# Table and x in two transfers, the first weight chunk whole behind them, and another order in the opening of a decoder layer kernel

## Chip, cores and metric

The kernel runs on the eight cores of one Trainium2 chip. Each core computes 64 of the 512 tokens of one decoder layer. The metric is the device time of the slowest core in microseconds (us), so one late core sets it.

## What is computed

```python
h = rms_norm(x, ffn1_norm)
x = x + 0.5 * (silu(h @ w_gate) * (h @ w_up)) @ w_down      # first FFN, 1024 -> 2816 -> 1024
h = rms_norm(x, mix_norm); z = h @ w_in                      # pool group | q | k | v
x = x + concat[rms_norm(pool), rms_norm(attention)] @ w_out
x = x + 0.5 * SwiGLU_2(rms_norm(x))                          # second FFN
x = x + sigmoid(rms_norm(x) @ w_ple_gate) * (p @ w_ple_proj)
```

All of it is float32. The change touches only the opening of the first FFN: the gain `ffn1_norm`, the sum of squares of x for `rms_norm`, and the first products with `w_gate` and `w_up`.

## The kernel before

All weights come as one stream of 160 chunks of 128x1024 float32 (512 KB each), in the order in which they are used. SyncE (SP) issues every load from one queue (L353 to L363) into a ring of buffers; a buffer is loaded again once TensorE (PE) is through with it (`w_used`). The weights of the first 66 chunks are split in two: `hi`, a rounded copy, which ScalarE (ACT) makes (`round_to`, L393 to L401), and `lo`, what rounding left over, which VectorE (DVE) makes by a subtraction (`lo_to`, L581 to L586). The activations are split in the same way: for each of eight 128-row tiles k of x, ACT writes `h[:, k, 0]` = x times gain, rounded (L415), and DVE writes `h[:, k, 1]`, the rest (L590).

PE multiplies each chunk in eight tiles. `hi` of the weights meets both parts of h (128x384, L790), `lo` of the weights meets only the rounded part (128x192, L792). From chunk 3 on the two stand in turn, as pairs. For chunks 0 to 2 they are two passes: eight products with `hi`, then eight with `lo`, so that PE can begin before `lo` is made. The order there is hi of chunk 0, hi of 1, lo of 0, lo of 1, hi of 2, lo of 2. Chunk 3 waits for its `lo`.

Since `rms_norm` divides each token by one number, that number is found beside the products: ACT squares x in two halves (L423), DVE adds the eight tiles down to one in three steps (L602 to L604), and PE sums it over the partitions with a matrix of ones (L832). ACT then takes the reciprocal root (L406, L407), and DVE multiplies the sums of the gate and up products with it (L616). After every second chunk, ACT copies a part of the products out of PSUM (`part_lo`, L431), and DVE adds the rest (L611); from chunk 4 on PE waits for the L611 of the bank pair that it is to use again.

The opening is written by hand. SP issues the gain table (25 KB), half of x (384 KB), the left half of chunk 0 (256 KB), the other half of x, the right half of chunk 0, chunk 1 and so on. ACT rounds the left half of chunk 0 (L418) and DVE the right half (a cast, L597); each of them counts `first_hi` up by one. PE runs 17 products of ones first, which nobody reads (`keep_warm`, L802 to L806; one stands as two instructions in the trace), and one more between the eight products of the first pass, seven in all.

## Time and profile before

| | us |
|---|---|
| median of 3 runs | 275.05 (274.39 to 275.06) |
| the profiled execution | 275.15 |
| its span, on core 6, the slowest | 273.3 |
| spans of the other cores | 269.7 to 271.1 |
| PE busy | 265.2 (97%) |
| DVE busy | 143.7 (53%) |
| ACT busy | 127.5 (47%) |

The span runs from the first to the last instruction of a core; 275.15 - 273.3 = 1.85 us lie around it. "Granted clock" is the share of TensorE's full clock (2.4 GHz) that the chip allowed; at the lower level (1.2 GHz) it is 0.5. A PE that is called busy may still run products that nobody reads, as the products of ones do. Times within the trace count from the start of the span.

### The profile page before, as it was taken

To read this page: it belongs to the slowest core of one execution; us is meant where nothing else is said; L and a number is where in the kernel's file an instruction comes from. 1 tells how busy PE (TensorE), PEld (TensorE's weight loads), DVE (VectorE), ACT (ScalarE), POOL (GpSimd) and SP (SyncE) were. 2 spreads that over 40 slices of the span, in tenths; PEclk is the share of its full clock that TensorE was granted. 3 is DMA by queue.
4 is the path that set the end of the run, shared out by engine and by line. 5 is a ranking of instruction groups with operands and counts; after the bars stand their busy time and mean duration, and the time that the engine had idled before them with its cause. 6 is when DMAs were issued, how large, how long until landed. Compare 5 with 4: busy or idle time off the path is not lost.

```text
span 273.3 us, 4439 instructions; the slowest of 8 cores (269.7 to 273.3 us)
## 1 busy us (share of the span) xinstructions
PE 265.2 (97%) x1819; PEld 218.2 (80%) x1819; DVE 143.7 (53%) x240; ACT 127.5 (47%) x224; POOL 2.9 (1%) x11
## 2 busy tenths in 40 slices
PE   8799999999999999999999999999999999999992
PEld 8799999999999999999999995657533334766672
DVE  0798999989898989885555435362420101000012
ACT  1796777676766667684444133553212110300031
POOL 0000000000000000000000020000000000000000
PEclk9999999999999999999999999999999999999999
DMA  5999999999999999999999999999999999999701
GB/s 97 368 323 354 338 344 349 343 340 343 300 328 336 339 332 345 345 340 344 339 342 348 334 319 345 324 330 327 352 341 345 345 342 334 337 333 329 258 2 38
DMA packets 15187, 85.93 MB, mean 314 GB/s; under 512 B 1856, under 2 KB 2240, under 8 KB 7104
## 3 DMA queue, kind: packets, MB, share of 16 engines
q1 hardware_dynamic: 15168, 85.66, 93.0%
q8 instruction: 14, 0.23, 0.4%
q14 instruction: 5, 0.04, 0.0%
HBM read 85.39 MB, written 0.26 MB: 313 GB/s over the span
## 4 chain that ended last, share of the span: by engine, by line
PE 88%; DVE 4%; DMA 3%; ACT 2%; SPq 1%; issue 0%; DVEq 0%
PE bank L790 35%; PE bank L863 33%; PE bank L792 16%; DMA twice<-in_weights 3%; DVE lo L584 2%; PE bank L797 2%; ACT hi L400 1%; PE bank L965 1%; PE bank L941 0%; DVE gate_up L611 0%; DVE gate_up L616 0%; PE bank L984 0%; PE bank L979 0%; PE bank L974 0%; DVE x_sq L602 0%
## 5 line engine op out<-in xcount | busy, mean ns | idle before, releaser
L790 PE MATMUL bank<-h,hi 128*128 128x384 f32 x352 | 101.7, 365 | 1.5 <-ACT hi L418 1.2
L584 DVE TENSOR_TENSOR lo<-twice,hi 128x1024 fp32r<-128x1024 f32 x66 | 80.1, 1222 | 15.7 <-ACT hi L400 15.4
L792 PE MATMUL bank<-h,lo 128*128 128x192 f32 x352 | 85.5, 253 | 0.0
L400 ACT ACTIVATE hi<-twice 128x1024 fp32r<-128x1024 f32 x65 | 68.0, 1051 | 17.3 <-PE bank L792 16.4
L790 PEld LDWEIGHTS bank<-h,hi 128*128 128x128 f32 x352 | 65.8, 188 | 2.1 <-ACT hi L418 1.4
L792 PEld LDWEIGHTS bank<-h,lo 128*128 128x128 f32 x352 | 65.6, 191 | 0.0
L863 PE MATMUL bank<-twice,h_f 128*64 128x512 f32 (+5 forms) x278 | 53.1, 475 | 0.0
L790 PE MATMUL bank<-act,hi 128*128 128x384 f32 x176 | 51.1, 364 | 0.0
L792 PE MATMUL bank<-act,lo 128*128 128x192 f32 x176 | 44.3, 252 | 0.0
L863 PEld LDWEIGHTS bank<-twice,h_f 128*64 128x64 f32 (+1 forms) x278 | 24.5, 143 | 20.7 <-issue 18.2
L792 PEld LDWEIGHTS bank<-act,lo 128*128 128x128 f32 x176 | 33.6, 191 | 0.0
L790 PEld LDWEIGHTS bank<-act,hi 128*128 128x128 f32 x176 | 33.0, 188 | 0.0
L759 DVE SCALAR_TENSOR_TENSOR act_nat<-bank,stat,gate_s 128x512 f32<-128x512 f32 (+1 forms) x3 | 2.1, 707 | 33.7 <-PE bank L863 33.7
L431 ACT ACTIVATE part_lo<-bank 128x384 f32<-128x384 f32 x22 | 10.7, 486 | 15.2 <-PE bank L792 15.2
L611 DVE TENSOR_TENSOR gate_up<-bank,part_lo 128x384 f32<-128x384 f32 x22 | 12.2, 556 | 7.0 <-ACT part_lo L431 7.0
L863 PE MATMUL bank<-twice,act 128*64 128x256 f32 x128 | 14.9, 380 | 0.0
L616 DVE TENSOR_TENSOR gate_up<-gate_up,rstd 128x384 f32<-128x384 f32 x22 | 12.3, 559 | 3.1
L863 PE MATMUL bank<-raw,h_f 128*64 128x512 f32 (+3 forms) x90 | 13.9, 433 | 0.0
L438 ACT ACTIVATE silu<-gate_up 128x192 f32<-128x192 f32 x22 | 8.0, 364 | 10.5 <-DVE gate_up L616 10.5
L863 PEld LDWEIGHTS bank<-twice,act 128*64 128x64 f32 x128 | 9.1, 137 | 4.7 <-issue 0.2
L554 ACT ACTIVATE gate_s<-bank,stat 128x512 f32<-128x512 f32 (+1 forms) x3 | 2.0, 651 | 21.2 <-PE bank L863 21.2
L804 PE MATMUL bank<-ones 128*128 128x128 f32 x48 | 9.7, 364 | 1.4 <-POOL stat L374 1.1
(139 smaller groups left out, 163.0 us busy)
## 6 DMA issues: line engine op xcount, KB each, us to landing
twice<-in_weights SPq DMA_DIRECT2D x63, 1024.0 KB, 23.1
raw<-in_weights SPq DMA_DIRECT2D x22, 512.0 KB, 15.0
twice<-in_weights SPq DMA_DIRECT2D x11, 512.0 KB, 13.1
x_t<-in_x SPq DMA_DIRECT2D x2, 384.0 KB, 6.8
consts<-in_consts SPq DMA_DIRECT2D x1, 672.0 KB, 36.1
twice<-in_weights SPq DMA_DIRECT2D x2, 256.0 KB, 7.2
out<-x_nat SPq DMA_DIRECT2D x2, 64.0 KB, 2.0
out<-x_nat SPq DMA_DIRECT2D x4, 32.0 KB, 1.9
```

Of the source, the lines that this page charges most:

```text
L400: nc.scalar.activation(hi_slot(c)[:], raw[SLOT[c]], ACT.Copy).then_inc(w_hi_act, 1)
L431: nc.scalar.activation(part_lo[:], psum[:, 2 * b:2 * b + 2, TOK:2 * TOK], ACT.Copy).then_inc(gu_copied, 1)
L438: nc.scalar.activation(silu[:], gate_up[:, 0, :], ACT.Silu).then_inc(silu_done, 1)
L584: nc.vector.tensor_tensor(lo[SLOT[c]][:], raw[SLOT[c]], f32(hi_slot(c)[:]), ALU.subtract)\
L611: link(nc.vector.tensor_tensor(gate_up[:], psum[:, 2 * b:2 * b + 2, 0:TOK], part_lo[:], ALU.add))
L616: nc.vector.tensor_tensor(gate_up[:], gate_up[:], rstd1[:].unsqueeze(1).broadcast_to([P, 2, TOK]), ALU.mult).then_inc(gu_scaled, 1)
L790: ins = nc.tensor.matmul(dst[:, 0:2 * TOK], w[0], x.rearrange("p a t -> p (a t)"), start=first, stop=False)
L792: ins = nc.tensor.matmul(dst[:, 0:TOK], w[1], x[:, 0, :], start=False, stop=last)
L797: return nc.tensor.transpose(dst, src, ident[rows, rows])
L804: nc.tensor.matmul(bank[7][:, 0:P], ones[:], ones[:], start=True, stop=True)
L863: return nc.tensor.matmul(dst, x, raw[SLOT[c]][:, col:col + n], start=first, stop=last)
L965: ins = nc.tensor.matmul(pv[rows, :], v_f[0:keys, n, rows], p[:, two, rows], start=n == 0, stop=n == 1)
```

## The change

Table and x come from one tensor of the host, 56 columns for the table (50 used) and 8x192 for x, into one buffer. SP issues it in two transfers: table and the first half of x (412 KB), then the other half (384 KB). Chunk 0 follows whole, as every other chunk does. ACT makes all eight h tiles, then rounds the left half of chunk 0, squares half of x, rounds chunk 1, squares the other half, rounds chunk 2. DVE makes all eight rests of h, then the cast of the right half, lo of chunks 0 and 1, the first addition of squares, lo of chunk 2, the other two additions. PE runs 20 products of ones and none between the first eight; its order is hi of 0, lo of 0, hi of 1, lo of 1, hi of 2, lo of 2.

```diff
-WARM_UP = 17
+WARM_UP = 20
...
-            sp.dma_start(table[:], table_in).then_inc(table_loaded, 16)
-            sp.dma_start(x_t[:, 0:HALF, :], x_in[:, 0:HALF, :]).then_inc(x_loaded[0], 16)
-            sp.dma_start(raw[0][:, 0:COLS], first_chunk[:, 0:COLS]).then_inc(first_loaded, 16)
-            sp.dma_start(x_t[:, HALF:KD, :], x_in[:, HALF:KD, :]).then_inc(x_loaded[1], 16)
-            sp.dma_start(raw[0][:, COLS:], first_chunk[:, COLS:]).then_inc(raw_loaded[0], 16)
-            for c, n, when in LOADS[1:]:
+            middle = TABLE_ROOM + HALF * TOK
+            sp.dma_start(table_x[:, 0:middle], x_in[:, 0:middle]).then_inc(x_loaded[0], 16)
+            sp.dma_start(table_x[:, middle:], x_in[:, middle:]).then_inc(x_loaded[1], 16)
+            for c, n, when in LOADS:
...
             for part in range(2):
-                round_to(2 + part)
                 cols = slice(part * HALF, (part + 1) * HALF)
                 nc.scalar.activation(x_sq[:, cols, :], x_t[:, cols, :], ACT.Square).then_inc(x_squared, 1)
+                round_to(2 + part)
             round_to(5)
...
             for k in range(KD):
-                if k == HALF + 1:
-                    dve.wait_ge(first_hi, 1)
-                    dve.wait_ge(raw_loaded[0], 16)
-                    nc.vector.tensor_copy(hi[0][:, COLS:], raw[0][:, COLS:]).then_inc(first_hi, 1)
                 dve.wait_ge(h1_hi, k + 1)
                 h_lo(k, GAIN1).then_inc(h1_ready, 1)
-            lo_to(3)
+            dve.wait_ge(raw_loaded[0], 16)
+            nc.vector.tensor_copy(hi[0][:, COLS:], raw[0][:, COLS:]).then_inc(last_hi, 1)
+            lo_to(2)
             dve.wait_ge(x_squared, 2)
             link(nc.vector.tensor_tensor(x_sq[:, 0:4, :], x_sq[:, 0:4, :], x_sq[:, 4:8, :], ALU.add))
+            lo_to(3)
             link(nc.vector.tensor_tensor(x_sq[:, 0:2, :], x_sq[:, 0:2, :], x_sq[:, 2:4, :], ALU.add))
...
-                        pe.wait_ge(first_hi, k // HALF + 1)
+                        if k % HALF == 0:
+                            pe.wait_ge((first_hi, last_hi)[k // HALF], 1)
                         pe.wait_ge(h1_ready, k + 1)
-                        if k:
-                            keep_warm(1)
...
-            gate_up_pass(0, 0)
-            pe.wait_ge(w_hi_act, 1)
-            gate_up_pass(1, 0)
-            for c in range(2):
+            for c in range(HI_FIRST):
+                if c:
+                    pe.wait_ge(w_hi_act, c)
+                gate_up_pass(c, 0)
                 wait_chunk(c)
                 gate_up_pass(c, 1)
-            pe.wait_ge(w_hi_act, 2)
-            gate_up_pass(2, 0)
-            wait_chunk(2)
-            gate_up_pass(2, 1)
```

ScalarE's instructions from its start to chunk 2, before. In all listings of this kind the numbers behind `hi`, `lo` and `twice` (the ring's buffers of two chunks) only tell buffers apart: `hi_126` and `lo_70` are chunk 0, `hi_127` and `lo_71` chunk 1, and so on.

```order
L415 ACTIVATE h<-x_t,table 128x192 [waits x_loaded0,table_loaded]
L415 ACTIVATE h<-x_t,table 128x192 x3
L418 ACTIVATE hi_126<-twice_53 128x512 [waits first_loaded]
L415 ACTIVATE h<-x_t,table 128x192 [waits x_loaded1]
L415 ACTIVATE h<-x_t,table 128x192 x3
L400 ACTIVATE hi_127<-twice_53 128x1024 [waits raw_loaded1]
L423 ACTIVATE x_sq<-x_t 128x768
L400 ACTIVATE hi_128<-twice_54 128x1024 [waits raw_loaded2]
L423 ACTIVATE x_sq<-x_t 128x768
L400 ACTIVATE hi_129<-twice_54 128x1024 [waits raw_loaded3]
```

The same place on ScalarE now; here all numbers are one higher (`hi_127` is chunk 0, `hi_128` chunk 1):

```order
L412 ACTIVATE h<-table_x 128x192 [waits x_loaded0]
L412 ACTIVATE h<-table_x 128x192 x3
L412 ACTIVATE h<-table_x 128x192 [waits x_loaded1]
L412 ACTIVATE h<-table_x 128x192 x3
L414 ACTIVATE hi_127<-twice_54 128x512 [waits raw_loaded0]
L418 ACTIVATE x_sq<-table_x 128x768
L398 ACTIVATE hi_128<-twice_54 128x1024 [waits raw_loaded1]
L418 ACTIVATE x_sq<-table_x 128x768
L398 ACTIVATE hi_129<-twice_55 128x1024 [waits raw_loaded2]
L398 ACTIVATE hi_130<-twice_55 128x1024 [waits raw_loaded3]
```

Each square moved ahead of a rounding, and the rounding of chunk 0 behind all of h. VectorE from its start to chunk 4, before:

```order
L590 SCALAR_TENSOR_TENSOR h<-x_t,table,h 128x192 [waits h1_hi] x5
L597 CAST hi_126<-twice_53 128x512 [waits raw_loaded0,first_hi]
L590 SCALAR_TENSOR_TENSOR h<-x_t,table,h 128x192 [waits h1_hi] x3
L584 TENSOR_TENSOR lo_70<-twice_53,hi_126 128x1024 [waits first_hi]
L584 TENSOR_TENSOR lo_71<-twice_53,hi_127 128x1024 [waits w_hi_act]
L584 TENSOR_TENSOR lo_72<-twice_54,hi_128 128x1024 [waits w_hi_act]
L602 TENSOR_TENSOR x_sq<-x_sq 128x768 [waits x_squared]
L603 TENSOR_TENSOR x_sq<-x_sq 128x384 [waits dve_chain]
L604 TENSOR_TENSOR sq_sum<-x_sq 128x192 [waits dve_chain]
L584 TENSOR_TENSOR lo_73<-twice_54,hi_129 128x1024 [waits w_hi_act]
L584 TENSOR_TENSOR lo_74<-twice_55,hi_130 128x1024 [waits w_hi_act]
```

And VectorE now:

```order
L590 SCALAR_TENSOR_TENSOR h<-table_x,h 128x192 [waits h1_hi] x8
L597 CAST hi_127<-twice_54 128x512 [waits raw_loaded0]
L584 TENSOR_TENSOR lo_71<-twice_54,hi_127 128x1024 [waits last_hi,first_hi]
L584 TENSOR_TENSOR lo_72<-twice_54,hi_128 128x1024 [waits w_hi_act]
L600 TENSOR_TENSOR x_sq<-x_sq 128x768 [waits x_squared]
L584 TENSOR_TENSOR lo_73<-twice_55,hi_129 128x1024 [waits w_hi_act,dve_chain]
L602 TENSOR_TENSOR x_sq<-x_sq 128x384
L603 TENSOR_TENSOR sq_sum<-x_sq 128x192 [waits dve_chain]
L584 TENSOR_TENSOR lo_74<-twice_55,hi_130 128x1024 [waits w_hi_act]
L584 TENSOR_TENSOR lo_75<-twice_56,hi_131 128x1024 [waits w_hi_act]
```

The cast stands behind the eight rests of h, and lo of chunk 2 went between the first and second addition. TensorE from its start to the sum over partitions, now:

```order
L803 MATMUL bank<-ones 128x128 [waits memsets]
L803 MATMUL bank<-ones 128x128 x19
L789 MATMUL bank<-h,hi_127 128x384 [waits h1_ready,first_hi]
L789 MATMUL bank<-h,hi_127 128x384 [waits h1_ready] x3
L789 MATMUL bank<-h,hi_127 128x384 [waits h1_ready,last_hi]
L789 MATMUL bank<-h,hi_127 128x384 [waits h1_ready] x3
L791 MATMUL bank<-h,lo_71 128x192 [waits w_lo_dve]
L791 MATMUL bank<-h,lo_71 128x192 x7
L789 MATMUL bank<-h,hi_128 128x384 [waits w_hi_act]
L789 MATMUL bank<-h,hi_128 128x384 x7
L791 MATMUL bank<-h,lo_72 128x192 [waits w_lo_dve]
```

Before, its first pass was eight times one product of `hi_126` with a product of ones between, and lo of chunk 0 stood behind hi of chunk 1.

## Rows read from the trace of the kernel before

**Rows 1.** The page: PE's busy time, and DMA and its rate in 40 slices.

```profile
PE 265.2 (97%) x1819; PEld 218.2 (80%) x1819; DVE 143.7 (53%) x240; ACT 127.5 (47%) x224; POOL 2.9 (1%) x11
...
GB/s 97 368 323 354 338 344 349 343 340 343 300 328 336 339 332 345 345 340 344 339 342 348 334 319 345 324 330 327 352 341 345 345 342 334 337 333 329 258 2 38
```

**Rows 2.** Spans and granted clock of the cores.

```profile
core 2: 271.1 us, clock 0.990
...
core 6: 273.3 us, clock 1.000
```

**Rows 3.** Stretch 30 to 60, core 0 above, core 6 below; (x) counts instructions.

```profile
30.00:60.00 30.00, 30.00 (x213) 30.00 (x213) 28.49 (x44) 21.61 (x36) 0.00 (x0) 1.00 1.00 338
...
30.00:60.00 30.00, 30.00 (x209) 30.00 (x208) 28.12 (x43) 21.15 (x36) 0.00 (x0) 1.00 0.99 344
```

**Rows 4.** PE's weight loads by time, core 6: start, us, what, [idle before].

```profile
26.27 0.19 PEld L790 LDWEIGHTS bank<-h,hi 128*128 128x128 f32 x1 [0.54 <-issue]
```

**Rows 5.** DVE by time, core 6; a merged row's us covers all its instructions.

```profile
7.73 1.45 DVE L590 SCALAR_TENSOR_TENSOR h<-x_t,table,h 128x192 fp32r<-128x192 f32 x4 [7.73 <-ACT h L415]
...
12.04 3.69 DVE L584 TENSOR_TENSOR lo<-twice,hi 128x1024 fp32r<-128x1024 f32 x3
15.65 0.95 DVE L602 TENSOR_TENSOR x_sq<-x_sq 128x768 f32<-128x768 f32 x1
...
17.50 2.35 DVE L584 TENSOR_TENSOR lo<-twice,hi 128x1024 fp32r<-128x1024 f32 x2
...
24.94 2.35 DVE L584 TENSOR_TENSOR lo<-twice,hi 128x1024 fp32r<-128x1024 f32 x2
```

**Rows 6.** ACT by time, core 6.

```profile
7.24 1.49 ACT L415 ACTIVATE h<-x_t,table 128x192 fp32r<-128x192 f32 x4 [5.22 <-DMA x_t<-in_x]
8.63 0.61 ACT L418 ACTIVATE hi<-twice 128x512 fp32r<-128x512 f32 x1
9.85 1.49 ACT L415 ACTIVATE h<-x_t,table 128x192 fp32r<-128x192 f32 x4 [0.60 <-DMA x_t<-in_x]
...
12.69 0.83 ACT L423 ACTIVATE x_sq<-x_t 128x768 f32<-128x768 f32 x1
13.43 1.04 ACT L400 ACTIVATE hi<-twice 128x1024 fp32r<-128x1024 f32 x1
```

**Rows 7.** SP's issues by time, core 6.

```profile
0.74 0.39 SPq L354 DMA_DIRECT2D table<-in_table  x1
1.18 0.42 SPq L355 DMA_DIRECT2D x_t<-in_x  x1
1.64 0.43 SPq L356 DMA_DIRECT2D twice<-in_weights  x1
...
2.59 0.43 SPq L358 DMA_DIRECT2D twice<-in_weights  x1
```

**Rows 8.** DMA issues, core 6, from 2.0 to 2.15 and from 3.0 to 3.2: us to landing.

```profile
twice<-in_weights SPq DMA_DIRECT2D x1, 256.0 KB, 6.3
...
twice<-in_weights SPq DMA_DIRECT2D x1, 512.0 KB, 8.6
twice<-in_weights SPq DMA_DIRECT2D x1, 256.0 KB, 8.0
```

**Rows 9.** PE by time, core 6.

```profile
1.11 6.96 PE L804 MATMUL bank<-ones 128*128 128x128 f32 x34 [1.11 <-POOL stat L374]
9.30 0.44 PE L790 MATMUL bank<-h,hi 128*128 128x384 f32 x1 [1.22 <-ACT hi L418]
...
16.12 1.59 PE L790 MATMUL bank<-h,hi 128*128 128x384 f32 x8
...
18.41 0.51 PE L832 MATMUL bank<-sq_sum,ones 128*128 128x192 f32 x2
```

**Rows 10.** Stretches 9 to 12 and 12 to 15 on core 2; the third number from the end is the granted clock.

```profile
9.00:12.00 3.00, 2.47 (x11) 2.47 (x12) 1.62 (x5) 2.21 (x6) 0.00 (x0) 0.65 1.03 368
12.00:15.00 3.00, 3.00 (x18) 3.00 (x17) 2.85 (x4) 3.00 (x4) 0.00 (x0) 0.78 1.01 333
```

More of the change, by code:

```diff
@@ L121 @@
 TABLE = SINK + QP
+TABLE_ROOM = 56
 K_MASK = 0
@@ L132, with layer @@
 HALO, LATER, OWNS = slice(0, P), slice(OWN, OWN + P), slice(P, TOK)
-def layer(nc, weights, x_in, table_in, consts_in, out):
+def layer(nc, weights, x_in, consts_in, out):
     es = ExitStack()
@@ L142, in sem @@
             return es.enter_context(nc.semaphore(name))
-        table = sb("table", [P, TABLE])
         ones = sb("ones", [P, P])
@@ L168, in layer @@
         sq_sum, rstd1 = at("sq_sum", [P, TOK], sums_at), at("rstd1", [P, TOK], sums_at)
+        table_at = region(TABLE_ROOM)
         x_at, h_at = region(KD * TOK), region(2 * KD * TOK)
+        table_x = at("table_x", [P, TABLE_ROOM + KD * TOK], table_at)
+        table, x_t = table_x[:, 0:TABLE], table_x[:, TABLE_ROOM:].rearrange("p (k t) -> p k t", k=KD)
         s_at, act_at, hi_at = region(6 * TOK), region(NF * 2 * TOK), region(HI_SLOTS * CHUNK)
@@ L239, in layer @@
         x_loaded = [sem(f"x_loaded{i}") for i in range(2)]
-        table_loaded, consts_loaded = sem("table_loaded"), sem("consts_loaded")
+        consts_loaded = sem("consts_loaded")
         memsets, mask_rounded = sem("memsets"), sem("mask_rounded")
@@ L243, in layer @@
         h1_hi, h1_ready = sem("h1_hi"), sem("h1_ready")
-        first_loaded, first_hi = sem("first_loaded"), sem("first_hi")
+        first_hi, last_hi = sem("first_hi"), sem("last_hi")
         x_squared, sq_summed, stat1_done, rstd1_ready = (
@@ L410, in _ @@
             act.preload_act_table_set("natural_log_exp_and_others")
-            act.wait_ge(table_loaded, 16)
-            for part in range(2):
-                act.wait_ge(x_loaded[part], 16)
-                for k in range(part * HALF, (part + 1) * HALF):
-                    nc.scalar.activation(h[:, k, 0, :], x_t[:, k, :], ACT.Copy, scale=gain(GAIN1 + k)).then_inc(h1_hi, 1)
-                if part == 0:
-                    act.wait_ge(first_loaded, 16)
-                    nc.scalar.activation(hi[0][:, 0:COLS], raw[0][:, 0:COLS], ACT.Copy).then_inc(first_hi, 1)
+            for k in range(KD):
+                if k % HALF == 0:
+                    act.wait_ge(x_loaded[k // HALF], 16)
+                nc.scalar.activation(h[:, k, 0, :], x_t[:, k, :], ACT.Copy, scale=gain(GAIN1 + k)).then_inc(h1_hi, 1)
+            act.wait_ge(raw_loaded[0], 16)
+            nc.scalar.activation(hi[0][:, 0:COLS], raw[0][:, 0:COLS], ACT.Copy).then_inc(first_hi, 1)
             rounded[0] = 1
             for part in range(2):
-                round_to(2 + part)
                 cols = slice(part * HALF, (part + 1) * HALF)
                 nc.scalar.activation(x_sq[:, cols, :], x_t[:, cols, :], ACT.Square).then_inc(x_squared, 1)
+                round_to(2 + part)
             round_to(5)
@@ L582, in lo_to @@
                 for c in range(split[0], min(n, C_MIX)):
-                    dve.wait_ge(*((w_hi_act, c) if c else (first_hi, 2)))
+                    if c:
+                        dve.wait_ge(w_hi_act, c)
+                    else:
+                        dve.wait_ge(first_hi, 1)
+                        dve.wait_ge(last_hi, 1)
                     nc.vector.tensor_tensor(lo[SLOT[c]][:], raw[SLOT[c]], f32(hi_slot(c)[:]), ALU.subtract)\
@@ L1194 @@
     weights = weight_stream(a)
+    table = small_table(a)
     eye = np.eye(P, dtype=np.float32)
@@ L1197 @@
         "in_weights": weights,
-        "in_table": small_table(a),
     }
@@ L1208 @@
             **shared,
-            "in_x": np.ascontiguousarray(local.reshape(TOK, KD, P).transpose(2, 1, 0)),
+            "in_x": np.concatenate([table, np.zeros((P, TABLE_ROOM - TABLE), np.float32),
+                                    local.reshape(TOK, KD, P).transpose(2, 1, 0).reshape(P, -1)], 1),
             "in_consts": np.concatenate([
@@ L1217, in dram @@
         return nc.dram_tensor(name, v.shape, F32, kind="ExternalInput").ap()
-    ins = [dram(n) for n in ("in_weights", "in_x", "in_table", "in_consts")]
+    ins = [dram(n) for n in ("in_weights", "in_x", "in_consts")]
     out = nc.dram_tensor("out", [OWN, D], F32, kind="ExternalOutput").ap()
```

4 lines of the change are left out of this document (2 added, 2 removed).

## The prediction

> **What bounds the kernel now.** First the page: TensorE (PE) is busy 97% of the span, and the DMA rate holds at some 340 GB/s up to slice 38 of 40 and then falls to almost nothing [rows 1]. The weights are all in about 257 us after the start, so the end is not set by the loads but by PE, which still works some 10 us longer. Then the cores: the slowest is core 6 with 273.3 us, though its granted clock is 1.000, while core 2, the next, takes 271.1 us at 0.990 [rows 2]. Counting instructions in one stretch in which PE never idles shows why: core 0 gets through 213 products in 30 us, core 6 through 209 [rows 3]. Core 6 goes 1.9% slower with the same code and the same clock, over the whole first FFN of about 140 us: 2.6 us, the whole distance to the other cores. I call this the slow pace; its cause is not in the trace.
>
> The change touches the first 20 us only, so the question is where the opening hands over to this unbroken stretch. Going forward from the opening, the last time core 6's PE waits is at 26.27, for 0.54 us [rows 4]. It is the first product of chunk 6, and it waits for that chunk's lo: VectorE (DVE) starts it at 24.94 with one behind it, and the two take 2.35, so the first ends at about 26.2 [rows 5]. DVE has had hardly a gap since 12.04. So **DVE's chain, from the first lo to the lo of chunk 6, sets the start of the PE-bound stretch**, and whatever it gains or loses moves all that follows. PE itself has 0.54 us of cover.
>
> **The first part, the loads.** On core 6 the first half of x is there at 7.2 (ScalarE, ACT, starts on it at 7.24 [rows 6]). The left half of chunk 0 lands 1.64 + 6.3 = 7.9 [rows 7, 8], the other half of x at 9.8 [rows 6], the right half of chunk 0 at 2.59 + 8.0 = 10.6 [rows 7, 8]. The change has two effects:
> - The second half of x no longer stands behind 256 KB of chunk 0. Those took 7.9 - 7.2 = 0.7 us, so it lands at 9.1.
> - Chunk 0 complete has the same bytes ahead of it as before, 10.6, but the queue starts on x when the table was issued, at 0.74 instead of 1.18 [rows 7]. If everything shifts with it, all landings come s = 0.44 us earlier. If the early transfers are held up by something other than their issue (384 KB took 6.0 us to land, far more than its bytes need at the later 340 GB/s), s may be 0; with fewer and longer pieces it may be 0.55. I take s = 0.35, nearer to the issue's own 0.44, since all landings follow from a queue that runs without a gap.
>
> **The second part, ACT and DVE up to chunk 3.** ACT needs 1.49 us for four h tiles [rows 6], so it is through with h at 9.1 + 1.5 = 10.6 - s, just when chunk 0 is there. Then it rounds the left half (0.61), squares (12.69 to 13.43, 0.74), and rounds chunk 1 (1.04) [rows 6]: hi of chunk 1 stands at 10.6 + 0.61 + 0.74 + 1.04 = 13.0 - s. DVE ends its eight rests of h 1.9 us after ACT begins the last four (7.24 to 7.73 + 1.45 [rows 5, 6]), at 11.0 - s, makes the cast and lo of chunk 0 by about 12.6 - s, and so waits for hi of chunk 1. From 13.0 on it has no gap: lo of chunk 1, 1.15; lo of chunk 2, 1.15; the three additions, 15.65 to 17.50, 1.85 [rows 5]. The second square is done by 13.8 - s and hi of chunk 2 by 14.8 - s, ahead of their users, the first addition at 14.15 and lo of chunk 2 at 15.1 (the addition is 0.95 of the 1.85). DVE reaches lo of chunk 3 at 13.0 + 1.15 + 1.15 + 1.85 = 17.15 - s. Before it was 17.50. **The gain is 0.35 + s, so 0.7 us with s = 0.35.** It ends at 0.35 with s = 0, and a wait that I overlook between DVE and ACT (each hand-over costs up to 0.1) could take another 0.15, so the bounds are 0.2 and 0.9. Spreading the squares by itself gains nothing on DVE: the same instructions stand there, only the first addition now fills time behind lo of 1 instead of standing behind lo of 2.
>
> From lo of chunk 3 to the lo of chunk 6 the order on ACT and DVE is the same as before, and the 8.8 us in between stay.
>
> **The third part, PE.** Before, it began the first pass at 9.30 [rows 9], with seven products of ones in it. Now it begins when the left half is rounded, 10.6 + 0.61 + 0.06 = 11.3 - s, with no product of ones between. One chunk in two passes takes 18.41 - 16.12 = 2.29 us [rows 9], three of them 6.9, the sum over partitions 0.36: chunk 3 starts at 18.6 - s, and three chunks of eight pairs at 0.29 each (6.96) bring it to chunk 6 at 25.5 - s. DVE has the lo ready at 26.27 - 0.35 - s = 25.9 - s. So PE still waits, 0.4 us, and the later start of its first pass costs nothing as long as that cover is there. The three more products of ones at the beginning (0.41 us each: 6.96 over 17 [rows 9]) end at 9.3, ahead of 11.3 - s, and are free. The lost 7 products of ones (0.4 us each) are no gain of their own: their place was in time in which PE would have waited for DVE.
>
> **The fourth part, the rest.** The loads of the late stages run on some 10 us ahead of PE at the end [rows 1], so a PE that is 0.7 us earlier finds its chunks. All else is the same code.
>
> **Sum.** 275.15 for the profiled execution, less 0.7, gives 274.45; the median shown is 0.10 under that execution, so 274.35. I forecast 274.4, that is -0.25%. A measurement of this kernel can tell about 0.3% (0.8 us) from no change, so my own forecast lies within it.
>
> **Rival 1, the clock (the slower side).** PE's real work now starts later and the time between the products of ones and the first pass grows: on core 6 from 1.2 [rows 9] to 11.0 - 9.3 = 1.7 us. Core 2 shows what such a wait can lead to: its granted clock was 0.65 from 9 to 12 and 0.78 from 12 to 15 [rows 10], part of each stretch at 1.2 instead of 2.4 GHz. That loses 0.35 x 3 + 0.22 x 3 = 1.7 us of work at full speed. Before, a part of it fell on products of ones and the rest on the 0.54 cover; now only 0.4 us cover it: +1.3. It decides only where it hits the core with the slow pace, since the others have over 2 us to spare: 274.4 + 1.3 = 275.7, from 1.1 us of loss on slower than before. For it: the longer gap. Against it: one core of eight lost its clock before, core 6 did not. The Trainium skill, page "TensorE: Matmul & The Clock Gate", section "What's actually happening", gives an idle engine the lower clock and a busy one the higher; by that rule alone every core with the longer gap would start low, and the time would be that of this rival. Core 6, with its gap of 1.2 us and a clock of 1.000 [rows 2, 9], did not follow it.
>
> **Rival 2, no core at the slow pace.** The slow pace is on one core of eight after its last wait. If that is a throw after each wait and no core gets it, the slowest core is that of core 2's kind: 271.1 + 1.85 - 0.7 = 272.3. Against it: all three runs shown and the profiled one lie at 274.4 to 275.2, as if it always hit one.
>
> **Rival 3, the loads don't move.** s is 0 and the hand-overs eat half of the 0.35: 275.0, no change. For it: the first 384 KB took 6.0 us from issue to landing, so the issue time was hardly what held them.
>
> **Rival 4, more than I think.** The early transfers profit from longer pieces beyond s = 0.55, or PE's wait at chunk 6 goes: 273.7 to 274.2.
>
> **How the numbers follow.** Forecast (274.2 to 274.9) 0.56; rival 1 (275.2 to 276.1) 0.14; rival 2 0.10; rival 3 (274.9 to 275.2) 0.11; rival 4 0.09. Faster by over 0.3% means below 274.2: rivals 2 and 4 and 0.08 of the forecast's lower edge, 0.27. Slower means above 275.9: about half of rival 1, 0.07, and 0.03 for what I don't see, 0.10. Within: 0.63. The range leaves out rival 2 and the top of rival 1: 273.7 to 275.7.
>
> **What would show it.** In the trace after: x's second half should land at 8.6 to 9.1 and chunk 0 at 10.1 to 10.6 on core 6; lo of chunk 3 should start on DVE at 16.7 to 17.2; PE should still wait at the first product of chunk 6, 0.2 to 0.5 us, and go on at 25.4 to 25.9. One core should have 209 products in 30 us of the first FFN. I am wrong if chunk 0 lands no earlier than before, if PE's first pass shows a granted clock under 1 on the slowest core, or if PE waits for lo of chunks 0 to 2.

## The result, and the profile after

| | before | changed |
|---|---|---|
| median of 17 runs each, us | 275.05 (272.21 to 275.51) | 273.49 (271.18 to 274.12) |
| profiled execution, us | 275.15 | 273.41 |
| its span (slowest core), us | 273.3 (core 6) | 271.6 (core 5) |

The ratio is 0.9947, 95% interval 0.9923 to 0.9971: faster by 0.53%, 1.56 us. The forecast was 0.65 us faster, and its range ended at 273.7, so the time fell outside on the fast side. Ratios and counts here and below leave out executions in which the cores of a die ran much slower at a lower clock throughout, as happens to either kernel.

The page of the changed kernel, with the lines that answer to [rows 1] and its two issues for table and x (KB each, us to landing):

```profile
PE 263.2 (97%) x1811; PEld 216.5 (80%) x1811; DVE 143.9 (53%) x240; ACT 127.9 (47%) x224; POOL 2.8 (1%) x11
...
GB/s 170 318 326 347 338 345 329 352 332 340 343 335 326 300 339 346 339 335 350 344 332 349 341 341 308 319 352 335 339 340 340 339 350 345 330 322 322 319 36 39
...
table_x<-in_x SPq DMA_DIRECT2D x1, 412.0 KB, 3.3
table_x<-in_x SPq DMA_DIRECT2D x1, 384.0 KB, 5.3
```

The first slice (6.8 us) moved 170 GB/s where it had moved 97. The first half of x, now with the table in it, took 3.3 us to land. From the second slice on the rate is what it was. The cores, where [rows 2] stood:

```profile
core 3: 269.0 us, clock 0.997
core 4: 269.1 us, clock 1.000
core 5: 271.6 us, clock 1.000
core 6: 269.4 us, clock 0.996
core 7: 271.5 us, clock 0.999
```

Two cores are slow this time, again at full clock, and again by the pace. The stretch from 30 to 60, core 0 above and core 5 below, where [rows 3] stood:

```profile
30.00:60.00 30.00, 30.00 (x213) 30.00 (x212) 28.41 (x45) 21.40 (x36) 0.00 (x0) 1.00 1.00 339
...
30.00:60.00 30.00, 30.00 (x209) 30.00 (x208) 27.89 (x43) 20.90 (x35) 0.00 (x0) 1.00 0.99 338
```

209 against 213 products, the numbers of before. Then ACT of core 5 by time (start, us, what, [idle before, releaser]), where [rows 6] stood:

```profile
4.04 1.50 ACT L412 ACTIVATE h<-table_x 128x192 fp32r<-128x192 f32 x4 [2.03 <-DMA table_x<-in_x]
6.51 1.50 ACT L412 ACTIVATE h<-table_x 128x192 fp32r<-128x192 f32 x4 [0.97 <-DMA table_x<-in_x]
8.92 0.63 ACT L414 ACTIVATE hi<-twice 128x512 fp32r<-128x512 f32 x1 [0.91 <-DMA twice<-in_weights]
9.46 0.83 ACT L418 ACTIVATE x_sq<-table_x 128x768 f32<-128x768 f32 x1
10.62 1.06 ACT L398 ACTIVATE hi<-twice 128x1024 fp32r<-128x1024 f32 x1 [0.33 <-DMA twice<-in_weights]
```

Every transfer is there far earlier than I had it: x's second half at 6.5 (forecast 8.75), chunk 0 at 8.9 (forecast 10.25). ACT is through with h by 8.0 and waits 0.91 us for chunk 0. The first square then ends before chunk 1 is there, and ACT waits another 0.33: **chunk 1's landing, not ACT's own work, now sets when hi of chunk 1 is ready**. DVE and PE's weight loads on the same core, where [rows 5] and [rows 4] stood:

```profile
11.71 1.23 DVE L584 TENSOR_TENSOR lo<-twice,hi 128x1024 fp32r<-128x1024 f32 x1 [0.90 <-ACT hi L398]
12.85 0.95 DVE L600 TENSOR_TENSOR x_sq<-x_sq 128x768 f32<-128x768 f32 x1
13.84 1.23 DVE L584 TENSOR_TENSOR lo<-twice,hi 128x1024 fp32r<-128x1024 f32 x1
14.99 0.55 DVE L602 TENSOR_TENSOR x_sq<-x_sq 128x384 f32<-128x384 f32 x1
15.57 0.36 DVE L603 TENSOR_TENSOR sq_sum<-x_sq 128x192 f32<-128x192 f32 x1
15.85 2.35 DVE L584 TENSOR_TENSOR lo<-twice,hi 128x1024 fp32r<-128x1024 f32 x2
```

```profile
24.63 0.19 PEld L789 LDWEIGHTS bank<-h,hi 128*128 128x128 f32 x1 [0.54 <-issue]
```

DVE has no gap from 11.71 on and reaches lo of chunk 3 at 15.85 (17.50 before, 1.65 earlier). PE goes on at chunk 6 at 24.63 (26.27 before, 1.64 earlier), after the same wait of 0.54. The span is 1.7 shorter. So the gain arises wholly ahead of lo of chunk 3 and passes unchanged to the end. The medians over the eight cores say the same: lo of chunk 3 starts at 17.51 before and 15.91 after, and PE's stretch of chunk 6 at 26.31 and 24.71.

One rule holds within 0.1 us on all sixteen cores of the two traces: **span = start of chunk 6 + 244.3 us, or + 247.0 where the pace is slow** (290 ns instead of 284 for a pair of products). The experiments below are read with it.

### The profile page after: what moved, and what is told of

It reads as the page before. It is cut to its first block, busy times and chain, and to the rows that moved or that the text cites. A ratio compares the mean times of both kernels' runs of the same rounds, so it can differ in the third digit from the quotient of the medians.

```text
span 271.6 us, 4415 instructions; the slowest of 8 cores (268.9 to 271.6 us)
## 1 busy us (share of the span) xinstructions
PE 263.2 (97%) x1811; PEld 216.5 (80%) x1811; DVE 143.9 (53%) x240; ACT 127.9 (47%) x224; POOL 2.8 (1%) x11
## 4 chain that ended last, share of the span: by engine, by line
PE 88%; DVE 5%; DMA 3%; ACT 1%; SPq 0%; issue 0%; DVEq 0%
PE bank L789 36%; PE bank L857 33%; PE bank L791 16%; DMA twice<-in_weights 3%; DVE lo L584 3%; PE bank L796 2%; PE bank L959 1%; PE bank L935 0%; ACT hi L398 0%; DVE gate_up L610 0%; DVE gate_up L615 0%; PE bank L978 0%; PE bank L973 0%; PE bank L968 0%; DVE x_sq L600 0%
## 5 line engine op out<-in xcount | busy, mean ns | idle before, releaser
L789 PE MATMUL bank<-h,hi 128*128 128x384 f32 x352 | 100.2, 363 | 2.1 <-ACT hi L414 1.7
L584 DVE TENSOR_TENSOR lo<-twice,hi 128x1024 fp32r<-128x1024 f32 x66 | 80.3, 1222 | 16.7 <-ACT hi L398 16.3
L398 ACT ACTIVATE hi<-twice 128x1024 fp32r<-128x1024 f32 x65 | 68.1, 1053 | 18.1 <-PE bank L791 16.4
L857 PEld LDWEIGHTS bank<-raw,h_f 128*64 128x64 f32 x90 | 5.9, 137 | 6.2 <-issue 5.6
## 6 DMA issues: line engine op xcount, KB each, us to landing
raw<-in_weights SPq DMA_DIRECT2D x22, 512.0 KB, 18.1
```

Source lines behind the costliest of these rows:

```text
L398: nc.scalar.activation(hi_slot(c)[:], raw[SLOT[c]], ACT.Copy).then_inc(w_hi_act, 1)
L584: nc.vector.tensor_tensor(lo[SLOT[c]][:], raw[SLOT[c]], f32(hi_slot(c)[:]), ALU.subtract)\
L789: ins = nc.tensor.matmul(dst[:, 0:2 * TOK], w[0], x.rearrange("p a t -> p (a t)"), start=first, stop=False)
L857: return nc.tensor.matmul(dst, x, raw[SLOT[c]][:, col:col + n], start=first, stop=last)
```

## The experiments

They ran in five groups on four chips, none of them known to be the one above. Ratios are against the kernel before on the same chip, with 95% intervals. "Chunk 0", "chunk 1" are landings; "lo 3" is the start of lo of chunk 3 on DVE and "chunk 6" that of PE's first product with chunk 6. All these are medians over the eight cores of one profiled execution. In the table of each group the rows share a chip. Executions with the same loads on the same chip differ in these medians by up to 0.25 us at chunk 0 and 0.4 at chunk 1, so smaller differences say nothing. "Low clock" means a core whose mean granted clock is under 0.9935.

### Parts of the change apart

**table_apart** keeps the changed kernel, but moves the table in a transfer of its own ahead of x.

```diff
-sp.dma_start(table_x[:, 0:middle], x_in[:, 0:middle]).then_inc(x_loaded[0], 16)
+sp.dma_start(table_x[:, 0:TABLE], x_in[:, 0:TABLE]).then_inc(table_loaded, 16)
+sp.dma_start(table_x[:, TABLE_ROOM:middle], x_in[:, TABLE_ROOM:middle]).then_inc(x_loaded[0], 16)
...
+act.wait_ge(table_loaded, 16)
```

> The changed kernel with one thing undone: the table (128 pieces of 200 B) goes in a transfer of its own ahead of x, into the same buffer and from the same host tensor. Theory T, the table's transfer held up the queue's start: then the first half of x lands late again, at 5.5 to 7 us on the median core instead of 4.5, chunk 0 at about 10 instead of 8.8, and the kernel is over 1 us slower than the changed one, 274.6 to 275. Rival H, the halves of chunk 0 with their 2 KB pieces held it up: then only the issue moves, everything lands 0.44 us later, chunk 0 at 9.2, and the time is 273.5 to 274. Rival L, the host layout (rows of 6368 B instead of 6144 B) made it faster: as H here, no loss beyond 0.44.

**chunk0_halves** moves chunk 0 in two transfers of 256 KB, both behind x.

```diff
+sp.dma_start(raw[0][:, 0:COLS], first_chunk[:, 0:COLS]).then_inc(first_loaded, 16)
+sp.dma_start(raw[0][:, COLS:], first_chunk[:, COLS:]).then_inc(raw_loaded[0], 16)
-for c, n, when in LOADS:
+for c, n, when in LOADS[1:]:
...
-act.wait_ge(raw_loaded[0], 16)
+act.wait_ge(first_loaded, 16)
```

> The changed kernel with one thing undone: chunk 0 goes in two transfers of 256 KB, left and right half, both behind x; ACT waits for the left half only. Theory T (table): x lands as in the changed kernel (4.5 and 6.6 us on the median core), chunk 0 complete at 8.8 to 9.2, the time 273.3 to 273.8. Rival H (2 KB pieces of the halves slow the opening): chunk 0 complete at 9.8 or later, chunk 1 at 11.5 or later, the time 274.3 or more.

**loads_only** has the changed kernel's transfers with the old orders: each square behind its rounding, the additions behind lo of chunk 2, PE's passes hi 0, hi 1, lo 0, lo 1, and the 17 products of ones with seven more between.

```diff
-WARM_UP = 20
+WARM_UP = 17
...
-lo_to(2)
+lo_to(3)
 dve.wait_ge(x_squared, 2)
 link(nc.vector.tensor_tensor(x_sq[:, 0:4, :], ...))
-lo_to(3)
...
```

> The kernel before with the transfers of the changed one and only what they force (chunk 0 is rounded behind all of h, the cast behind all rests of h); squares, additions, TensorE's order, 17 products of ones and the seven between the first products as before. If all of the gain is the loads: DVE's chain starts when chunk 0 is there (8.8) plus its cast and rounding, and lo of chunk 3 starts at 15.9 to 16.2 against 17.5 before; time 273.3 to 273.8, as the changed kernel. If the spread order carries part of the gain, 274 to 274.7.

**order_only** is the reverse: the five old transfers, and the changed kernel's orders on ACT, DVE and PE with its 20 products of ones.

> The kernel before with its five transfers (table, half of x, left half of chunk 0, half of x, right half), but every order of the changed one (squares ahead of the roundings, additions spread, TensorE hi and lo in turn, 20 products of ones and none between). My prediction's working without its load terms gives about nothing: chunk 0 complete at 10.4, ACT through with h at 11.3, so hi of chunk 1 at 13.7 and lo of chunk 3 at 17.85 against 17.5: 0.2 to 0.4 us slower than before, 275.2 to 275.5. If the spread is worth something by itself, it is under 274.7.

| kernel | x half 1 | x half 2 | chunk 0 | chunk 1 | lo 3 | chunk 6 | ratio |
|---|---|---|---|---|---|---|---|
| table_apart | 6.06 | 7.68 | 10.07 | 11.70 | 16.95 | 26.2 | 0.9982 (0.9944 to 1.0020) |
| chunk0_halves | 4.56 | 7.28 | 9.91 | 11.10 | 16.35 | 25.21 | 0.9986 (0.9956 to 1.0016) |
| loads_only | 4.56 | 7.20 | 9.24 | 11.12 | 16.98 | 26.26 | 0.9986 (0.9961 to 1.0011) |
| order_only | 6.02 | 10.22 | 10.96 | 12.12 | 18.1 | 27.92 | 1.0008 (0.9985 to 1.0031) |

No ratio tells its kernel from no change, so none of these runs gives a part's share of the time; the landings separate better. order_only has the old transfers and loads_only the new ones: chunk 0 lands 10.96 - 9.24 = 1.72 us apart, chunk 1 12.12 - 11.12 = 1.00. Two things each delay chunk 0: the table's own transfer by 10.07 - 9.24 = 0.83 us, and the cut of chunk 0 in two by 9.91 - 9.24 = 0.67, with the same bytes ahead. The table's transfer costs chunk 1 0.58. The cut costs it nothing (11.10 against 11.12), and lo 3 of chunk0_halves (16.35) is within the spread of the changed kernel's in the groups below (15.99 to 16.3). Since hi of chunk 1 waits for chunk 1's landing, **the table's transfer matters to the rest and the cut of chunk 0 does not**. ACT's rows of table_apart (core 3) and then of loads_only (core 3) show it:

```profile
8.24 1.49 ACT L414 ACTIVATE h<-table_x 128x192 fp32r<-128x192 f32 x4 [0.65 <-DMA table_x<-in_x]
10.08 0.63 ACT L416 ACTIVATE hi<-twice 128x512 fp32r<-128x512 f32 x1 [0.34 <-DMA twice<-in_weights]
```

```profile
6.79 1.49 ACT L412 ACTIVATE h<-table_x 128x192 fp32r<-128x192 f32 x4 [1.00 <-DMA table_x<-in_x]
9.30 0.63 ACT L414 ACTIVATE hi<-twice 128x512 fp32r<-128x512 f32 x1 [1.02 <-DMA twice<-in_weights]
11.28 1.06 ACT L398 ACTIVATE hi<-twice 128x1024 fp32r<-128x1024 f32 x1 [1.35 <-DMA twice<-in_weights]
```

The early loads alone bring lo 3 to 16.98, only some 0.5 us ahead of the 17.51 of before (17.3 and 17.6 in two more traces of it on another chip): the old orders don't use them. loads_only also has a low clock on 50 of 96 cores, and chunk 6 begins no earlier than before (26.26 against 26.31). The new orders alone bring lo 3 0.6 us and chunk 6 1.6 us later: with chunk 0's right half late and no work between, PE's first pass began at 11.8 to 13.1, and the clock was low on 57 of 88 cores. Cores 0 and 2 of order_only from 12 to 15 us (the third number from the end is the granted clock):

```profile
12.00:15.00 3.00, 3.00 (x20) 2.74 (x21) 2.77 (x4) 3.00 (x4) 0.00 (x0) 1.00 0.98 313
...
12.00:15.00 3.00, 3.00 (x10) 3.00 (x11) 2.78 (x4) 3.00 (x4) 0.00 (x0) 0.50 0.99 332
```

10 products against 20 in the same time, with a granted clock of 0.50, the lower of the two levels (1.2 GHz): rival 1's mechanism. It did not happen in the recorded trace of the changed kernel, whose eight cores were all granted 1.00 from 9 to 15 us. That order_only is no slower than before in spite of it may lie in the pace (not shown beyond this trace): none of its eight traced cores had the slow pace, and the slowest took 272.9 us, where before a core at the slow pace took 273.3.

### The orders, with the new loads

**after_again** is the changed kernel on the second chip.

> The changed kernel once more, beside the others of this set on one chip. It should repeat: chunk 0 there at 8.6 to 9.2 us on the median core, lo of chunk 3 on DVE at 15.8 to 16.3, PE at chunk 6 at 24.6 to 25.1, and 273.2 to 274.0 us. The landings of two executions can differ by some 0.4 us.

**squares_back** puts the squares and additions back in their old places.

```diff
-    nc.scalar.activation(x_sq[:, cols, :], x_t[:, cols, :], ACT.Square).then_inc(x_squared, 1)
     round_to(2 + part)
+    nc.scalar.activation(x_sq[:, cols, :], x_t[:, cols, :], ACT.Square).then_inc(x_squared, 1)
...
-lo_to(2)
+lo_to(3)
 dve.wait_ge(x_squared, 2)
 link(nc.vector.tensor_tensor(x_sq[:, 0:4, :], ...))
-lo_to(3)
```

> The changed kernel with the squares behind the roundings of chunks 1 and 2 again on ACT, and all three additions behind lo of chunk 2 on DVE. Theory S (the spread order carries part of the gain, now that the loads are early): hi of chunk 1 is bound by its landing (10.7) either way, so lo of chunk 3 starts within 0.2 us of the changed kernel's, and the time is the same within 0.3 us. Rival: it starts earlier, since lo of chunk 1 no longer waits for a square ahead of hi of chunk 1, 0.3 us faster. Rival: ACT's square between hi of 1 and hi of 2 makes lo of chunk 2 late as it did before (hi of 2 at 13.5 to 13.7) and DVE idles about 0.8 us: 0.5 us slower or more.

**pe_order_back** gives PE its old order of passes.

```diff
-for c in range(HI_FIRST):
-    if c:
-        pe.wait_ge(w_hi_act, c)
-    gate_up_pass(c, 0)
-    wait_chunk(c)
-    gate_up_pass(c, 1)
+gate_up_pass(0, 0)
+pe.wait_ge(w_hi_act, 1)
+gate_up_pass(1, 0)
+for c in range(2):
+    wait_chunk(c)
+    gate_up_pass(c, 1)
+...
```

> The changed kernel with TensorE's order hi of 0, hi of 1, lo of 0, lo of 1 as before, nothing else. If the order of the passes only matters through the clock: PE now waits for hi of chunk 1 (landing 10.7 plus rounding 1.05, so until 11.8) with nothing to do after hi of chunk 0, from about 10.9 on; cores whose granted clock falls in the opening go from under one in ten to four in ten or more, and these start chunk 6 over 1 us late. The median time is then 274.2 to 274.8. If the order doesn't matter, 273.2 to 274.0 and clocks as in the changed kernel.

**table_and_tile** loads the table with the first of x's tiles, and the other three of the first half in a transfer of their own.

```diff
+first = TABLE_ROOM + TOK
+sp.dma_start(table_x[:, 0:first], x_in[:, 0:first]).then_inc(table_loaded, 16)
-sp.dma_start(table_x[:, 0:middle], x_in[:, 0:middle]).then_inc(x_loaded[0], 16)
+sp.dma_start(table_x[:, first:middle], x_in[:, first:middle]).then_inc(x_loaded[0], 16)
...
```

> The changed kernel with its first transfer in two: table and the first tile of x (128 pieces of 992 B), then the three other tiles of the first half (pieces of 2304 B). It tells why the table's own transfer of 200 B pieces costs 1.3 us at the arrival of chunk 0. Theory P (the small pieces): x's first half lands at 4.6 to 5.2 and chunk 0 at 9.0 to 9.4, at most 0.5 later than in the changed kernel, 273.3 to 274.1. Rival N (one more transfer at the head of the queue, whatever it carries): the first half lands at 6 or later, chunk 0 at 9.8 or later, 274.3 to 275.

| kernel | chunk 0 | chunk 1 | lo 1 | lo 3 | chunk 6 | ratio |
|---|---|---|---|---|---|---|
| after_again | 9.09 | 11.05 | | 16.3 | 25.27 | one comparable run: 273.85 us |
| squares_back | | | 12.15 | 16.89 | 25.69 | 0.9973 (0.9947 to 1.0000) |
| pe_order_back | | | | 16.13 | 24.97 | 0.9961 (0.9940 to 0.9983) |
| table_and_tile | 9.73 | 11.26 | | | | 0.9967 (0.9939 to 0.9995) |

With the squares back, lo 3 is 0.6 to 0.8 us later than in pe_order_back and after_again. DVE of squares_back, core 4:

```profile
11.86 1.23 DVE L584 TENSOR_TENSOR lo<-twice,hi 128x1024 fp32r<-128x1024 f32 x1 [0.82 <-ACT hi L398]
13.54 1.23 DVE L584 TENSOR_TENSOR lo<-twice,hi 128x1024 fp32r<-128x1024 f32 x1 [0.46 <-ACT hi L398]
14.68 0.95 DVE L600 TENSOR_TENSOR x_sq<-x_sq 128x768 f32<-128x768 f32 x1
```

After lo of chunk 1 DVE waits 0.46 us for hi of chunk 2, since on ACT the first square now stands between hi of 1 and hi of 2. In the changed kernel the square lies in ACT's wait for chunk 1, and the first addition fills DVE's wait for hi 2. In the kernel before, DVE came to lo of 0 so late that it waited only 0.11 us there on core 6: hi of 2 was ready at 14.47 [rows 6], when DVE was just through with lo of 1. So **with the new loads the spreading is worth 0.6 us at lo 3**; with the old ones no run has it by itself, and order_only, which has it with the other orders, is later. PE's order of passes matters little: without it PE waits 0.3 instead of 0.5 at chunk 6, and DVE is where it was. A low clock was expected on four cores in ten and came on 13 of 96. table_and_tile has one more transfer, and chunk 0 lands 0.64 after after_again's, x's second half 0.73.

### The clock, and the additions on GpSimd

**after_third** is the changed kernel again; **warm17** and **warm23** have 17 and 23 products of ones in place of 20.

```diff
-WARM_UP = 20
+WARM_UP = 23
```

> The changed kernel beside the three others of this set. 273.2 to 274.0 us, PE at chunk 6 at 24.6 to 25.2, granted clock under 0.9935 (that is, a fall in the opening) on at most one core in ten.

> The changed kernel with 17 products of ones at the start instead of 20. Two kernels that began the first pass at about 10 us after 17 or at 12 us after 20 products had a fallen clock on half of their cores. Theory C (the three more products guard the clock): the gap before the first pass grows from about 0.3 to 1.4 us to 1.5 to 2.6 us, four cores in ten or more fall, these start chunk 6 over 1 us late, and the median time is 0.3 to 1.0 us longer than the changed kernel's. Rival: the three products do nothing, share of falls and time as in the changed kernel.

> The changed kernel with 23 products of ones instead of 20. They end at 9.2 to 10.5 us, so on cores where chunk 0 is early they delay the first pass by up to 0.8 us, over the wait of 0.6 at chunk 6 only by a little. Theory C: no core falls; time as the changed kernel's or up to 0.3 us shorter in the median. Rival: the delay counts, 0.3 us longer.

**pool_sums** moves the three additions from DVE to GpSimd.

```diff
-dve.wait_ge(x_squared, 2)
-link(nc.vector.tensor_tensor(x_sq[:, 0:4, :], ...))
-lo_to(3)
-link(nc.vector.tensor_tensor(x_sq[:, 0:2, :], ...))
-nc.vector.tensor_tensor(sq_sum[:], ...).then_inc(sq_summed, 1)
+pool.wait_ge(x_squared, 2)
+pool.tensor_tensor(x_sq[:, 0:4, :], ...).then_inc(pool_chain, 1)
+...
```

> The changed kernel with the three additions of squares on GpSimd, idle there, instead of DVE. DVE's chain loses 1.85 us, so lo of chunk 3 starts about 1.9 us earlier (14.1 instead of 16.0) unless the two engines hinder each other, and PE no longer waits at chunk 6: a gain of its 0.6 us wait, 272.8 to 273.4. Rival: GpSimd is slow, the sum comes later than 17 us, PE waits for it at the sum over partitions and the rest of the chain (the root, L615) is late: no gain or up to 1 us slower.

| kernel | cores with a low clock | ratio |
|---|---|---|
| before | 13 of 256 | |
| warm17 | 30 of 56 | 0.9966 (0.9938 to 0.9995) |
| after_third | 17 of 48 | 1.0007 (0.9971 to 1.0042) |
| warm23 | 12 of 96 | 0.9955 (0.9931 to 0.9980) |
| pool_sums | | 0.9972 (0.9941 to 1.0003) |

More products of ones, fewer low clocks: 54%, 35%, 13% of the cores. That part is clear on this chip. So is another: **the changed kernel has low clocks more often than the kernel before**, 35% of the cores against 5%. The times don't follow in order, since warm17 was faster than after_third, though with overlapping intervals; a low clock early costs a core only what the wait at chunk 6 doesn't cover. What made after_third's six runs no faster than before is open: the low clocks and the late weights below are both there.

pool_sums was expected to bring lo 3 1.9 us forward, and did not (16.20 against 16.14). The additions left DVE, but DVE's subtractions beside them became slower: three of them, 1.22 us each in the changed kernel, took 2.32, 2.02 and 1.61, or 5.80 us together, as they overlap a little. GpSimd and then DVE of core 6, and PE's sum over partitions that waits for GpSimd:

```profile
13.23 2.15 POOL L374 TENSOR_TENSOR x_sq<-x_sq 128x768 f32<-128x768 f32 x1 [12.17 <-ACT x_sq L424]
15.46 1.87 POOL L376 TENSOR_TENSOR x_sq<-x_sq 128x384 f32<-128x384 f32 x1
17.40 1.45 POOL L378 TENSOR_TENSOR sq_sum<-x_sq 128x192 f32<-128x192 f32 x1
```

```profile
14.14 5.80 DVE L590 TENSOR_TENSOR lo<-twice,hi 128x1024 fp32r<-128x1024 f32 x3 [0.46 <-ACT hi L404]
```

```profile
18.91 0.59 PE L826 MATMUL bank<-sq_sum,ones 128*128 128x192 f32 x2 [1.25 <-POOL sq_sum L378]
```

The additions take 5.5 us instead of 1.85. PE waits 1.25 us for them and comes to chunk 6 at 26.22 in the median core. So the two engines hinder each other here: DVE lost about what it was relieved of.

### One more transfer, late loads, two queues

In these traces the same kernel gained less than on the first chip, and the weights came later. Four more kernels, on one chip: **before_again** and **after_fourth** are the two kernels unchanged; **tiny_first** puts a transfer of 16 x 4 words ahead of all others; **two_queues** lets ACT issue x's second half on its own queue.

```diff
+sp.dma_start(spare[:], x_in[0:16, 0:4]).then_inc(spare_loaded, 16)
 sp.dma_start(table_x[:, 0:middle], x_in[:, 0:middle]).then_inc(x_loaded[0], 16)
```

```diff
-sp.dma_start(table_x[:, middle:], x_in[:, middle:]).then_inc(x_loaded[1], 16)
...
+act.dma_start(table_x[:, middle:], x_in[:, middle:]).then_inc(x_loaded[1], 16)
 act.preload_act_table_set("natural_log_exp_and_others")
```

> The kernel of before, for a trace on the chip that runs the others. If the chips of the experiments bring the weights more slowly than the recorded one (the theory of a gain that is given back at the end), its last weights land later than the recorded before had them (about 262.5 us on its cores) but seldom later than TensorE wants them, since its start at chunk 6 is about 1.5 us later than that of the changed kernel: from chunk 6 to the end 244 to 245 us on cores with products at 284 ns a pair. If the rival holds (nothing is given back, the smaller ratios are chance), its last weights land where the recorded ones did and the changed kernel's stage from chunk 6 to the end is no longer than this one's.

> The changed kernel once more, on the same chip as the trace of before above. Theory of late loads: TensorE stands at chunk 6 by 1.0 to 1.6 us earlier than in that trace, but on cores at 284 ns a pair the stretch from chunk 6 to the end is longer by 0.3 to 2 us, with TensorE waiting for weights after 200 us; ratio 0.997 to 0.999. Rival (nothing given back): the stretch is the same on both within 0.2, and the ratio is 0.994 to 0.996.

> The changed kernel with a transfer of 16 x 4 words ahead of all others, which nobody needs. If what the table cost in the kernel before was one more transfer on the queue, whatever its size (theory N), the first half of x, its second half and chunk 0 each land 0.5 to 1.2 us later than in after_fourth. If it was the table's own packets, small and one for each of 128 partitions (theory P), each lands within 0.2 us of after_fourth.

> The changed kernel with the second half of x issued by ScalarE on its own queue instead of behind the first on SyncE's. If the loads' bandwidth sets the opening (theory), the two halves of x share the engines: the first half lands 0.5 to 1.5 us later, the second and chunk 0 about where they did, and TensorE stands at chunk 6 within 0.3 us of after_fourth; ratio 0.995 to 1.0. If the single queue's issuing or its order sets it (rival), the second half and chunk 0 land 0.5 us or more earlier, chunk 6 starts as much earlier, and the ratio is 0.992 to 0.995.

| kernel | x half 1 | x half 2 | chunk 0 | chunk 1 | lo 3 | chunk 6 | ratio |
|---|---|---|---|---|---|---|---|
| before_again | 5.93 | 9.43 | 10.05 | 11.37 | 17.27 | 26.08 | |
| after_fourth | 4.40 | 6.95 | 8.78 | 10.64 | 15.99 | 24.94 | 0.9930 (0.9898 to 0.9962) |
| tiny_first | 5.00 | 7.56 | 9.38 | 11.48 | 16.78 | 25.64 | one run: 274.51 us |
| two_queues | 6.77 | 6.67 | 8.96 | 10.55 | 16.07 | 25.17 | 0.9998 (0.9969 to 1.0027) |

A transfer of 256 bytes that nobody waits for moves x and chunk 0 by 0.60 to 0.61 us each (theory N), chunk 1 by 0.84, and chunk 6 by 0.7. The first ACT rows of after_fourth and of tiny_first, core 0 of each:

```profile
4.30 1.49 ACT L412 ACTIVATE h<-table_x 128x192 fp32r<-128x192 f32 x4 [2.29 <-DMA table_x<-in_x]
```

```profile
4.99 1.49 ACT L415 ACTIVATE h<-table_x 128x192 fp32r<-128x192 f32 x4 [2.97 <-DMA table_x<-in_x]
```

So most of what the table's transfer cost at chunk 0 (0.83) is one more transfer at the head of the queue (0.60), of which the issue itself is some 0.44 [rows 7]. Its small packets do add something right behind them: x's first half landed 6.06 - 4.56 = 1.50 later in table_apart, and only 0.60 later in tiny_first. By chunk 0 little of that is left. Two queues gain nothing: the two halves of x share the engines, the first lands 2.4 us later, chunk 0 no earlier. The late first half also delays PE's first pass, and 20 of 88 cores had a clock under 0.9935, against 4 of 96 in after_fourth.

On this chip the changed kernel gained 0.7%, where the theory of late loads had expected 0.1 to 0.3%: the weights came early here. PE's weight loads waiting for weights after 200 us in after_third, core 6 (us in total, times, longest), and then the DMA rate of after_third and of after_fourth:

```profile
PEld bank L857 <- DMA twice<-in_weights: 2.2, 4, 0.7
PEld bank L857 <- DMA raw<-in_weights: 1.8, 3, 0.9
```

```profile
GB/s 146 312 326 345 325 334 331 333 327 331 348 316 347 330 340 341 329 336 340 336 338 343 333 338 327 306 337 326 354 322 343 322 342 323 351 339 322 327 85 42
```

```profile
GB/s 163 321 329 357 334 336 337 340 333 331 353 323 332 345 339 341 348 330 340 342 299 347 340 340 337 336 343 329 355 331 336 329 343 328 349 321 327 313 22 39
```

In the slice before the last, after_third still moves 85 GB/s where after_fourth moves 22. The last weights land at 264.5 us in the median core of after_third and at 261.2 in after_fourth; PE's products idle up to 2.0 us after 200 us in the one and never in the other. Where nothing is late, the span is again chunk 6 + 244.3. Some other cores, core 7 of warm23 for one, needed up to 247.7 at the quick pace. The last two runs asked for the kernel before on such a chip, and for warm23 once more.

> The kernel of before, traced once more, on whatever chip this run gets. If its last weights land at 264 us or later there, as in the traces of three of the experiments' four chips, the theory of late loads expects TensorE to wait little for them even so (0 to 0.5 us on most cores), since it comes to its last stage 1 to 1.5 us later than the changed kernel; if it waits as long as the changed kernel did (1 us or more on several cores), a gain in the opening would come through whole and the smaller ratios need another cause. If they land by 262.5, there is nothing to wait for, as in before_again.

> The changed kernel with 23 products of ones instead of 20, once more. If TensorE's clock in the opening is worth something beyond 20 (theory), fewer cores than 1 in 8 show a granted clock under 0.9935 and the ratio is 0.991 to 0.996. If 23 were only luck in the first comparison (rival), it is as after_fourth and after_third together: 0.993 to 1.001, with the same share of low clocks.

The runs fell on the chip of after_fourth. before_third had its last weights at 261.1 and no late wait, so whether the kernel before waits on a chip with late weights stays open. warm23_again had a low clock on 3 of 96 cores and a ratio of 0.9969 (0.9942 to 0.9995), after_fourth on 4 of 96 and 0.9930: on this chip three more products of ones show no gain. No version tried beats the changed kernel beyond its interval.

## Why the prediction missed

The direction held, and so did the path through DVE to chunk 6. One term, the loads, was sized wrongly by a rule that doesn't hold at the head of the queue, and two reasons beside it were wrong.

- **DVE's chain sets PE's start at chunk 6**: right. The forecast had 4.15 us from lo of chunk 1 to lo of chunk 3, the trace of the changed kernel 15.85 - 11.71 = 4.14. PE still waits at chunk 6 (0.54; forecast 0.4), and what is gained there (1.64) is gained at the end (1.7).
- **The loads**: the step that failed, "Chunk 0 complete has the same bytes ahead of it as before, 10.6", with s = 0.35. Landings at the head of the queue don't go by bytes alone. The table's own transfer held chunk 0 up by 0.83 (table_apart) and not by 0.35. The cut in two held its second half up by 0.67 (chunk0_halves), which I had at nothing. Together they make 1.5; measured were 10.44 - 8.78 = 1.66 on the recorded chip, 1.72 between order_only and loads_only, and 1.27 on the chip of before_again. Hi of chunk 1 was forecast at 13.0 - 0.35 = 12.65 and was ready at 11.77 (median core). Those 0.88 us are the whole miss: 0.7 + 0.88 = 1.58 against a gain of 1.60 at lo 3. What bounded it was a landing that the sum has no term for: chunk 1, 11.71 before and 10.66 after. Of those 1.05 us the table's transfer accounts for 0.58 and the cut of chunk 0 for nothing; the rest is not taken apart.
- **"Spreading the squares by itself gains nothing on DVE"**: wrong once the loads are early. squares_back shows the wait of 0.46 us that the old places leave. The sum had counted on a DVE without a gap, so the term itself was right, but it needs both parts: loads alone bring some 0.5 us at lo 3, orders alone lose 0.6, both bring 1.3 to 1.6. The traces of before that these are read against come from other chips for the first two.
- **PE's later first pass**: it was not later than its cover. It began at 9.60, not 10.95, since chunk 0 was early. The wait after the products of ones came out as forecast, 1.72 us on core 5 against 1.7, but by luck: the 20 products ended at 7.9 and not at 9.3 (6.77 us for all of them, no more than the 6.96 for 17 before), about as much too early as the first pass. It is longer than the 1.22 of [rows 9], and yet no clock fell in the profiled execution. Over all 17 runs 10 of 136 cores had a low one.
- **Rival 1** (clock) has a real mechanism, in order_only most of all, and the early loads don't exclude it: on the chip of after_third the changed kernel itself had it on 17 of 48 cores. Its price of 275.7 needed a low clock on a core at the slow pace. That did not occur on any of the 160 traced cores: 42 had a mean granted clock of 0.92 or less from 9 to 15 us, none of them with the slow pace; 20 had the slow pace. **Rival 2** (no slow pace) came in 3 of 17 runs, at 271.18 to 271.68; 27 of 136 cores took 271.0 us or more, as the slow pace makes them. **Rival 3** is refuted: chunk 0 came 1.66 us earlier. **Rival 4** had the right sign, but ended at 273.7, and its reason ("the early transfers profit from longer pieces") is only near: fewer transfers is what tiny_first shows. [rows 6, 7, 8] could have warned: 384 KB in 6.0 us from issue, and 0.7 for the next 256 KB. The head of the queue was plainly not going by bytes, and s should have been bounded by that.
- **The rest of the kernel**: unchanged on the recorded chip, as forecast. The weights' end at 257 us was read too early from [rows 1]: they had landed at 260.6 on core 6 and 261.4 in the median core. On three other chips they land some 2.5 to 4.5 us later still, and PE waits for them near the end; how much of the gain that takes is not shown, as no trace has the kernel before on such a chip.

## What to carry to other kernels

In an opening that waits for its first data, count transfers before bytes: each small one ahead of what is needed first costs about as much as 200 KB of a long one. Then look which landing the next engine waits for: chunk 0 came 0.67 us earlier by being whole, and nothing behind it did. Early loads are worth little in an order that lets an engine wait elsewhere, so try loads and order together, not each alone. And follow a gain to the last stage: it shows in full only as long as the loads of the end keep their lead on the chip at hand.
